# Norm sums moved over a block's end, two operand quarters loaded ahead of 0.75 MB, roundings of the first up pairs reordered

**Profiler page.** How to read it: one execution, slowest core, us unless ns; L and a number is a source line. 1 busy time by engine, 2 the same in 40 slices (tenths; PEclk the granted TensorE clock), 3 DMA queues, 4 the chain that set the end, 5 groups by cost and what they waited for, 6 DMA issues and landing times. The chain is left out here.

```text
span 2844.9 us, 56351 instructions
## 1 busy us (share of the span) xinstructions
PE 2693.0 (95%) x23298; PEld 2547.2 (90%) x23298; DVE 1716.6 (60%) x2428; ACT 972.9 (34%) x1622; POOL 904.8 (32%) x629
## 2 busy tenths in 40 slices
PE   6999999989899999999798999899998999999998
PEld 6998999879799999999797899766798999999997
DVE  6566666655744438888645666455467343388885
ACT  3122222223433433333313444333325333343332
POOL 2100000012343435666431110011133444366662
PEclk9999999999999999999899999999999999999999
DMA  4111111122233358666211001276322333576562
GB/s 114 48 55 55 55 56 57 50 75 95 72 98 113 98 181 268 188 201 197 75 39 45 26 29 40 68 285 267 112 98 79 102 107 104 192 260 207 185 197 101
DMA packets 369405, 333.75 MB, mean 117 GB/s; under 512 B 29360, under 2 KB 305632, under 8 KB 367104
## 3 DMA queue, kind: packets, MB, share of 16 engines
q1 hardware_dynamic: 333792, 273.10, 30.3%
q0 software_dynamic: 4608, 41.95, 3.8%
q10 hardware_dynamic: 30752, 14.99, 2.0%
HBM read 270.41 MB, written 59.57 MB: 116 GB/s over the span
## 5 line engine op out<-in xcount | busy, mean ns | idle before, releaser
L1743 POOL TENSOR_TENSOR d_lo<-d_raw,d_hi 128x512 fp32r<-128x512 f32 x224 | 409.4, 1846 | 282.9 <-ACT d_hi L1808 143.4
L1968 PE MATMUL G<-T_lo,wS_hi 128*128 128x262 f32 x768 | 221.5, 288 | 11.0 <-DVE T_lo L2105 11.0
L1735 POOL TENSOR_TENSOR wA_lo<-wA_raw,wA_hi 128x512 fp32r<-128x512 f32 x92 | 121.5, 1322 | 341.1 <-DVE wS_raw L2120 296.0
L1968 PE MATMUL G<-T_hi,wS_lo 128*128 128x262 f32 x768 | 220.4, 287 | 0.0
L1968 PE MATMUL G<-T_hi,wS_hi 128*128 128x262 f32 x768 | 220.2, 287 | 0.0
L1968 PE MATMUL G<-T_lo,d_hi 128*128 128x262 f32 x768 | 218.6, 285 | 0.0
L1968 PE MATMUL G<-T_hi,d_lo 128*128 128x262 f32 x768 | 218.3, 284 | 0.0
L1968 PE MATMUL G<-T_hi,d_hi 128*128 128x262 f32 x768 | 218.2, 284 | 0.0
L1808 ACT ACTIVATE d_hi<-d_raw 128x512 fp32r<-128x512 f32 x224 | 131.4, 621 | 199.0 <-DVE d_raw L2269 195.0
L233 PE MATMUL G<-h_x_lo,w_hi 128*128 128x350 f32 x768 | 178.5, 341 | 13.8 <-DVE h_x_lo L295 10.1
L1735 POOL TENSOR_TENSOR wS_lo<-wS_raw,wS_hi 128x512 fp32r<-128x512 f32 x128 | 167.5, 1331 | 54.8 <-ACT wS_hi L1776 54.8
(11 more groups left out here) (471 smaller groups left out, 8248.3 us busy)
## 6 DMA issues: line engine op xcount, KB each, us to landing
d_raw<-in_w_down SPq DMA_DIRECT2D x192, 256.0 KB, 3.4
kept_a<-ring SPq DMA_DIRECT2D x128, 262.0 KB, 3.0
T_raw<-kept_a SPq DMA_DIRECT2D x30, 1048.0 KB, 7.9
B_raw<-kept_a SPq DMA_DIRECT2D x24, 1048.0 KB, 6.1
wA_raw<-in_w_up SPq DMA_DIRECT2D x96, 256.0 KB, 3.3
d_spare<-in_w_down SPq DMA_DIRECT2D x64, 256.0 KB, 3.5
T_second<-kept_a SPq DMA_DIRECT2D x8, 1048.0 KB, 7.5
wS_raw<-in_w_up SPq DMA_DIRECT2D x32, 256.0 KB, 3.7
```

The lines of the kernel that those rows point to most:

```text
L1735: nc.gpsimd.tensor_tensor(self.low_of(x, p)[:, :, :], self.w_raw[p % 2][x][:, :, :], self.w_hi[p % 2][x][:, :, :], ALU.subtract).then_inc( ...
L1743: nc.gpsimd.tensor_tensor(self.d_lo[n % D_SLOTS][:, :, :], self.d_raw[n % D_SLOTS][:, :, :], self.d_hi[n % D_SLOTS][:, :, :], ALU.subtract ...
L1968: last = nc.tensor.matmul(self.bank(slot, c), w[u][:, j, :], moving[v][:, j, c * QUARTER:(c + 1) * QUARTER], start=(first and j == 0 and ( ...
```

**Timings so far.**

| what | value |
| --- | --- |
| median of three runs | 2849.85 us |
| profiled execution, its own time | 2846.65 us |
| its span | 2844.9 us |
| TensorE busy (PE) | 2693.0 us, 95% |
| VectorE busy (DVE) | 1716.6 us, 60% |
| ScalarE busy (ACT) | 972.9 us, 34% |
| GpSimd busy (POOL) | 904.8 us, 32% |
| last matmul of the first MLP begins | 1401.92 us |
| granted TensorE clock, 732.5 to 735.6 us (idle) and 735.6 to 741.0 us | 1.00 and 0.68 |
| granted TensorE clock, 763.2 to 769.0 us (idle) and 769.0 to 772.0 us | 0.84 and 0.50 |
| granted TensorE clock, 1402 to 1417 us (idle) and 1417 to 1422 us | 0.61 and 0.50 |
| DMA, 1055 to 1100 us (up meets down, first layer) | 311 GB/s mean, 13.99 MB |

**Task.**

```python
def rmsnorm(x, g):
    xf = x.astype(jnp.float32)
    y = xf * lax.rsqrt(jnp.mean(xf * xf, axis=-1, keepdims=True) + EPS)
    return (y * g.astype(jnp.float32)).astype(x.dtype)

def sq_relu_mlp(x, w_up, w_down):
    h = jax.nn.relu(x @ w_up)
    return (h * h) @ w_down
...
        h = h + mix.astype(h.dtype)
        h = h + sq_relu_mlp(rmsnorm(h, p["norm_mlp"][layer]), p["w_up"][layer], p["w_down"][layer])
        if layer == N_A_LAYERS - 1:
            ckv, krope = shared_kv(h, pos, p["norm_kv"], p["w_dkv"], p["kv_norm"], p["w_kr"])
```

**Patch.** The sum of squares for the norm behind the first MLP was formed wholly at the end of that MLP's block: eight squares on ScalarE, a copy and seven additions on VectorE. Now the first addition takes two squares at once, two additions stand among the last down steps, and the five that are left, with their squares, are issued at the start of `latents`. The remainders of the norm's input come one step later in VectorE's list. Where up meets down, the loads of T2 and T1 are issued ahead of one tile of `h` and one piece of down's weights (0.75 MB together). In up's first pairs ScalarE rounds T3 ahead of two weights of pair 1, and two weights of pair 2 ahead of three squares; VectorE forms S4 of pair 2 with the other sums. In down's first group a remainder of T2 comes one step earlier.

```diff
--- before.py
+++ after.py
@@ -1232,6 +1232,7 @@
                             lambda t: FINAL_ADD[t] + g_out0)
                 m.dve(dve)
                 k.n_dve = link.base + link.n
+    return m
 
 
 REC_LINKS = 32
@@ -1401,7 +1402,7 @@
     return [(x, n // D_STEPS, u) for x, u in SUM_STEPS.get(n % D_STEPS, ())]
 
 
-FIRST_DVE = (("low", "B11", 0, 1), ("exact", "T4", 2, 3), ("low", "T2", 3, 4), ("low", "T3", 5, 6), ("low", "T4", 7, 8),
+FIRST_DVE = (("low", "B11", 0, 1), ("exact", "T4", 2, 3), ("low", "T2", 2, 3), ("low", "T3", 5, 6), ("low", "T4", 7, 8),
              ("exact", "T1", 9, 11), ("low", "T1", 12, 13), ("low", "B22", 16, 17))
 SECOND_DVE = (("exact", "T3", -8, -7), ("exact", "T2", -6, -5), ("low", "B21", -4, -3), ("exact", "T4", -2, -1),
               ("low", "B11", 0, 1), ("low", "T2", 2, 3), ("low", "T3", 4, 5), ("low", "T4", 6, 7), ("exact", "T1", 8, 9),
@@ -1448,6 +1449,7 @@
 for name, group_of in FIRST_LOADS + [x for _, x in LATER_LOADS if x[1]]:
     BLOCK_LOADS[OPERAND_LOADS[name][0]] += 16
     OPERAND_IN[name, group_of] = BLOCK_LOADS[OPERAND_LOADS[name][0]]
+NORM_ADDS_AT = (len(DOWN) - 3, len(DOWN) - 2)
 TILE_ADDED = {2 * u + m: DOWN_AT[e, D_GROUPS - 1, u] + 1 for u in range(D_UNITS) for m, e in ((0, "P3"), (1, "P5"))}
 
 
@@ -1692,13 +1694,12 @@
         self.load_h(sp, 0)
         for n in (4, 5):
             self.load_piece(sp, n)
-        self.load_h(sp, 2)
-        self.load_piece(sp, 8)
         sp.wait_ge(self.up_done, self.at("up_done", PRODUCT["P6", last]))
         self.load_operand(sp, "T2", 0)
         sp.wait_ge(self.up_done, self.at("up_done", PRODUCT["P5", last]))
         self.load_operand(sp, "T1", 0)
-        for n in (9, 10):
+        self.load_h(sp, 2)
+        for n in (8, 9, 10):
             self.load_piece(sp, n)
         self.load_h(sp, 4)
         sp.wait_ge(self.a_stored[0], self.ring_stored(0))
@@ -1812,11 +1813,6 @@
             t = NORM_TILES[i]
             act.wait_ge(self.added, self.at("added", TILE_ADDED[t]))
             nc.scalar.activation(self.x_hi[:, t, :], k.h[:, t, :], copy).then_inc(k.hi_ready, 1)
-
-        def norm_square(i):
-            if i >= 3:
-                act.wait_ge(k.sq_added, self.sq_next + i - 2)
-            nc.scalar.activation(self.square(i), k.h[:, NORM_TILES[i], :], ACT.Square).then_inc(k.sq_ready, 1)
 
         def exact_22(j):
             exact("B22", j, 2 * j + 1, 1)
@@ -1866,10 +1862,10 @@
         early("E2", "P6", 0)
         high("T3", 0)
         weight("S4", 0)
+        for j in range(1, KH):
+            high("T3", j)
         weight("A11", 1)
         weight("A12", 1)
-        for j in range(1, KH):
-            high("T3", j)
         squares(KD - 2)
         early("E3", "P7", 0)
         for j in range(2):
@@ -1885,10 +1881,12 @@
         square("C11", 0)
         square("C21", 0)
         early("E2", "P6", 1)
+        weight("A11", 2)
+        weight("A12", 2)
         square("C22", 0)
         square("C12", 0)
         square("C11", 1)
-        for x in WEIGHTS:
+        for x in WEIGHTS[2:]:
             weight(x, 2)
         for i in range(2, PAIRS):
             early("E3", "P7", i - 1)
@@ -1931,11 +1929,12 @@
                 norm_high(n - len(DOWN) + 6)
         if self.latent_next:
             for i in range(2):
-                norm_square(i)
-            for i in range(2, KD):
+                self.norm_square(act, i)
+            for i in range(2, KD - 2):
                 norm_high(i)
-            for i in range(2, KD):
-                norm_square(i)
+            self.norm_square(act, 2)
+            for i in range(KD - 2, KD):
+                norm_high(i)
 
     def pe(self, pe):
         k, nc, g0 = self.k, self.k.nc, self.g0
@@ -2120,6 +2119,32 @@
         self.k.nc.vector.tensor_tensor(raw[out][:, :, :], raw[a][:, :, :], raw[b][:, :, :],
                                        op).then_inc(self.summed, 1)
 
+    def norm_square(self, act, i):
+
+        k = self.k
+        if i >= 3:
+            act.wait_ge(k.sq_added, self.sq_next + max(i - 3, 1) + 1)
+        k.nc.scalar.activation(self.square(i), k.h[:, NORM_TILES[i], :], ACT.Square).then_inc(k.sq_ready, 1)
+
+    def norm_add(self, dve, i):
+
+        k, total = self.k, self.k.rstd[:, :]
+        dve.wait_ge(k.sq_ready, self.sq_next + i + 1)
+        if i > 1:
+            dve.wait_ge(k.sq_added, self.sq_next + i)
+        k.nc.vector.tensor_tensor(total, total if i > 1 else self.square(0), self.square(i),
+                                  ALU.add).then_inc(k.sq_added, 1 if i > 1 else 2)
+
+    def norm_act_rest(self, act):
+
+        for i in range(3, KD):
+            self.norm_square(act, i)
+
+    def norm_dve_rest(self, dve):
+
+        for i in range(1 + len(NORM_ADDS_AT), KD):
+            self.norm_add(dve, i)
+
     def dve(self, dve):
         k, nc = self.k, self.k.nc
 
@@ -2206,13 +2231,12 @@
         add_early("C12", 0)
         scale_sum("C11", 0)
         take("C21", 0)
-        for x in SUMS[:3]:
+        for x in SUMS:
             self.sum_weights(dve, x, 2)
         inverse(1)
         scale_sum("C22", 0)
         scale_sum("C12", 0)
         take("C11", 1)
-        self.sum_weights(dve, "S4", 2)
         for i in range(2, PAIRS):
             take("C22", i - 1)
             take("C21", i - 1)
@@ -2284,15 +2308,6 @@
             nc.vector.tensor_tensor(self.x_lo[:, t, :], k.h[:, t, :], self.x_hi[:, t, :],
                                     ALU.subtract).then_inc(k.x_ready, 1)
 
-        def norm_add(i):
-            total = k.rstd[:, :]
-            dve.wait_ge(k.sq_ready, self.sq_next + i + 1)
-            if i == 0:
-                nc.vector.tensor_copy(total, self.square(i)).then_inc(k.sq_added, 1)
-            else:
-                dve.wait_ge(k.sq_added, self.sq_next + i)
-                nc.vector.tensor_tensor(total, total, self.square(i), ALU.add).then_inc(k.sq_added, 1)
-
         last = PAIRS - 1
         for _, x, g, half in BEFORE_DVE[:2]:
             low_operand(x, g, half)
@@ -2308,13 +2323,12 @@
             for x, g, u in down_sums(n):
                 sum_pieces(x, g, u)
             refills(n)
-            if self.latent_next and n >= len(DOWN) - 6:
-                norm_low(n - len(DOWN) + 6)
+            if self.latent_next and n > len(DOWN) - KD:
+                norm_low(n - len(DOWN) + KD - 1)
+            if self.latent_next and n in NORM_ADDS_AT:
+                self.norm_add(dve, NORM_ADDS_AT.index(n) + 1)
         if self.latent_next:
-            for i in range(6, KD):
-                norm_low(i)
-            for i in range(KD):
-                norm_add(i)
+            norm_low(KD - 1)
 
 
 class Keys:
@@ -2357,7 +2371,7 @@
 CQ_SQ_AT = CQ_AT + -(-KQ * T * 4 // 32) * 32
 
 
-def latents(k, keys):
+def latents(k, keys, m):
 
 
     nc, dr = k.nc, k.dram
@@ -2414,6 +2428,7 @@
 
             @block.scalar
             def _(act):
+                m.norm_act_rest(act)
                 act.wait_ge(cleared, 1)
                 for at in (0, ROPE):
                     act.dma_start(keys.cos[at:at + ROPE, :], dr["cos"]).then_inc(consts, 16)
@@ -2500,6 +2515,7 @@
                     nc.vector.tensor_tensor(in3(q32[:, t, :]), tile(k, g % 2), in3(k.rstd[:, :]),
                                             ALU.mult).then_inc(k.g_free, 1)
 
+                m.norm_dve_rest(dve)
                 link(nc.vector.memset(keys.pick[:, :, :], 0.0))
                 for c in range(NB):
                     link(nc.vector.memset(keys.pick[c * SIDE:(c + 1) * SIDE, c, :], 1.0 / SIDE))
@@ -3840,14 +3856,14 @@
         k.kept_h = nc.dram_tensor("kept_h", (KD - 1, P, T), F32, kind="Internal").ap()
         load_tokens(k)
         with ExitStack() as mem:
-            hgrn(k, dram["hg_wo"][0])
+            m = hgrn(k, dram["hg_wo"][0])
             for handle in k.passing_sems:
                 nc.gpsimd.sem_clear(handle)
             k.passing_sems.clear()
             mem.enter_context(nc.sbuf_tensor("xg_room", [P, 2 * KD, T], F32R))
             with ExitStack() as key_mem:
                 keys = alloc_keys(k, key_mem)
-                latents(k, keys)
+                latents(k, keys, m)
                 for handle in k.passing_sems:
                     nc.gpsimd.sem_clear(handle)
                 prompt_attention(k, keys, dram["a_scratch"])
```

**Outcome.** The edit saved 0.52% of the run time.

The changed kernel takes 2833.8 us in the median (the executions compared lie between 2832.53 and 2836.91 us), the kernel before beside it 2848.99 us. The ratio is 0.9948, 95% interval 0.9936 to 0.996: 15.2 us less. The profiled execution took 2832.53 us at a span of 2830.7 us. Of the changed kernel's six executions one took 8821.47 us, at a granted clock of 1.00 and for a reason that no row shows; the ratio leaves it out, and without it the median is 0.4 us lower.

What follows compares the result with a forecast made beforehand. The prediction took TensorE (95% busy) to bound the kernel, so only its idle stretches could be won. Its terms, 10 + 2 x (3 + 1.5 + 1) = 21 us, gave 2829 us, range 2817 to 2839.

Steps and rivals of the forecast that it cites:

- The block's end: Where the first MLP's block ends: about 10 us less idle for TensorE, last residual addition delayed an estimated 0.3 us.
- The moved chain: Five squares and additions moved over the block's end: estimated 8 us, with the norm product 12.7 us after the restart.
- T3's earlier rounding: Up's first pairs: T3 rounded before two weights takes the longest T_lo wait to nearly nothing, 3 us a layer.
- The two weights of pair 2: Up's first pairs: the 5.8 us wait for A11 goes, P4 then needs E3; 1.5 us a layer, part clock.
- Up to down: Where up meets down: earlier T2 and T1 loads, but one T2 remainder before addition 4; 1 us a layer.
- the low clock behind the pause: After the block's end: a pause of 4 to 5 us should still lower the clock, so nothing was added.
- The slower case, 2858 us: Up and down: tile 2 and piece 8 behind T1 stall VectorE's first down steps and P1; chance of slower 0.02.

**Why the prediction was right, and where its sizes were not.**

The main cause: the change brought 15.2 us, and it has two about equal parts. One is the block's end, where TensorE's idle time fell from 14.83 to 3.64 us, because VectorE's work behind the last residual addition shrank from 13.7 to 2.5 us: no norm addition stands there any more, five of them now follow the barrier. With that part alone the kernel took 2841.11 us against 2849.44 us, 8.3 us less. The other is the reordered work in up's first pairs and where up meets down: with that part alone it took 2840.74 us, 8.7 us less. The forecast of 2829 us, faster by 21 us, had the direction and the range (2817 to 2839) right.

- **The block's end, forecast as 10 us less idle time.** The mechanism held and the trace shows 11.2 us. It held that nothing comes back through a wait for the norm product: that product ran 1.1 us after the last moved addition (in one trace of this part alone it waited 0.2 us). But the slack was thinner than forecast. The moved chain was put at 8 us; the additions alone took 10.85 us, because GpSimd worked on the next weights at the same time: the two additions ahead of that took 1.25 us each, the three beside it 2.76, 1.90 and 3.26 us. In time the part gave 8.3 us (4 to 9 us by its interval). What is missing goes with a lower granted clock. In a stretch of 11 us, about 630 us behind the restart, in which TensorE never pauses, the clock was 0.69 or 0.84 in all six traces of kernels with this part and 1.00 in the two without it, which is 1.8 to 3.4 us. The forecast had no such term. Why the clock falls there is open, and two traces without the part are few. The clock also differs without any change: two executions of the kernel with this part alone were 7.3 us apart, with 145.0 and 142.0 us of idle time and 10.3 us between their busy times for the same matmuls.

- **T3's earlier rounding, forecast as 3 us a layer, 6 us.** This is the term that was mis-sized. The wait of 3.1 us for T3 in the first layer did go (to 0.3 us), and so did the 3.8 us in the second (to 0.7 us). But the two weights that moved behind T3 had GpSimd form their remainders while VectorE formed six remainders of its own: these took 6.17 us instead of 3.95 us, the sums for the norm in front of the MLP came late for TensorE, and it waited 1.8 us for them in each layer. With T3's order alone set back, the kernel took 2835.24 us against the changed kernel's 2833.8 us: worth about 1.4 us, perhaps nothing, not 6.

- **The two weights of pair 2 (the third pair), forecast as 1.5 us a layer.** The forecast that the product P4 would then wait for E3, ScalarE's copy of a product out of PSUM, came true. Counted from up's first matmul the copy comes only 1.8 us earlier (770.13 less 715.16 us, against 770.61 less 713.80 us), and the wait of 5.8 us for the weight A11 became one of 4.7 us for E3. Copying E3 ahead of three squares and five weights removed that wait with the low clock behind it (1.00 instead of 0.50 after it), and the kernel took 2820.87 us, 12.9 us less than the changed kernel. So this wait held almost as much as the whole change brought. What the two weights gave by themselves was not measured alone.

- **Up to down, forecast as 1 us a layer.** The traces show 0.2 and 1.7 us. Both halves of the reasoning show: the wait for down's first weight remainder fell from 2.06 and 3.50 us to 0.5 and 0.7 us, and the wait at down's first P6 grew from 3.27 and 1.07 us to 4.91 and 4.53 us, since a T2 remainder stands ahead of the addition that P6 needs. With that remainder one step later again both became 2.88 us. The earlier loads were not measured alone either.

- **What the sum lacked.** It counted waits, and in up and down the waits hardly changed in total: without the norm part TensorE was idle 151.2 us, against 151.9 us before. That kernel was faster mostly because its matmuls ran at full clock for longer; over all executions the lower clock cost it 53.9 us, the kernel before 60.1 us. So that this half came near its forecast (8.7 us of 11) is in part luck: it was added up from waits and came mostly from the clock, which the forecast named for one term only. For the block's end it set aside the low clock behind the pause, rightly: TensorE ran at 0.50 for 5.9 us after the short pause and for 5.4 us after the long one.

- **The slower case, 2858 us**, did not come. Tile 2 and piece 8 of down (0.80 MB together), now loaded behind T1, held nobody up: VectorE's first difference of down began 8.0 us after the last pair's P4 instead of 9.6 us, and its list ran on without a pause to the first additions. Pair 1's first product waited 0.2 us for a weight.

**What to carry to other kernels.**

A wait that is taken away is worth only the distance to the next one: before moving an instruction earlier, ask which instruction further down the same engine's list the waiting engine needs next, and move that one too; here one more move was worth 12.9 us, more than the wait of 4.7 us in each layer, as the clock behind it rose too. Work that need not be finished at a barrier should leave the block, if the engine that reads it has other products to run first. And when work changes its place, look at which engine now works beside it: a moved GpSimd instruction can lengthen VectorE's.

**What the runs showed of the hardware.**

VectorE and GpSimd slow each other when both work on SBUF. An addition of 128x1050 took 1.254 us on VectorE when GpSimd was idle and up to 3.259 us when GpSimd scaled and split weights beside it; GpSimd's scaling of 128x1024 took 1.90 us in the kernel before and 2.77 us beside the additions. The Trainium skill, page "SBUF — State Buffer", section "SBUF: two separate sides", says that the two share a port pair that one instruction holds for its whole length, also for a VectorE operation with two SBUF inputs against a GpSimd operation that reads SBUF. The trace agrees: GpSimd's instructions beside the three slowed additions ended at 1409.42, 1411.43 and 1414.79 us, and the additions at 1410.53, 1412.54 and 1415.90 us, each 1.11 us later, a little under the length of an addition alone.

The granted clock differs between executions of one kernel, and with it the time: ten executions of the kernel with the norm part alone had mean clocks from 0.977 to 0.982 and times from 2847.66 to 2835.61 us. A single trace of such a kernel does not settle a difference of a few microseconds.

The granted clock can fall while TensorE is busy without a pause: in the kernel after, from 2034.5 to 2038.2 us, it was 0.54 with TensorE busy for all 3.70 us and for the 13.5 us before. It fell among 32 matmuls of only 24 columns each. The same matmuls ran at 1.00 in the kernel before, so they alone do not bring it on.
